# Moving three groups of weight-sum transfers later in GpSimd's program, in a hybrid model's forward pass

## The chip, the cores and the metric

The kernel runs on one core of a Trainium2 chip. The metric is the device time of one execution in microseconds (us), as a median of several runs. Engines are named as in the profile: PE (TensorE) and PEld (its weight loads), DVE (VectorE), ACT (ScalarE), POOL (GpSimd) and SP (SyncE). Each engine works through its own instruction queue in order and meets the others at semaphores.

## The reference

A forward pass of 512 tokens (528 with 16 meta tokens), width 1024, in float32. Cut to its order:

```python
h = concat(meta_tokens, x)
# layer 0: differential + forgetting attention, then squared-ReLU MLP
# layer 1: retention, then squared-ReLU MLP
h = layer_norm(ALPHA * h + mixer(h));  h = layer_norm(ALPHA * h + square(relu(h @ w1)) @ w2)
# second block
proj = rmsnorm(x) @ w_in
score = einsum(relu(q_idx . k_idx), w_idx);  sel = top_k(score, 128)     # of the causal keys
p = softmax(q_lat . c_kv[sel] * scale + rel_bias[bucket(dist)])          # 16 heads
y_att = (p @ c_kv[sel] -> w_uv) @ w_att_out
y_ssm = gated_norm(ssd_scan(silu(conv(xbc)), dt, a)) @ w_ssm_out
x = x + (sigmoid(g_att) * y_att + sigmoid(g_ssm) * y_ssm) @ w_out
x = x + (silu(gate) * val) @ w_ffn_down          # gate, val = conv(rmsnorm(x) @ w_ffn_up)
return rmsnorm(x)
```

## The kernel before

**Weights and products.** SP streams all weights from HBM in chunks of 512 KB (`raw`, a ring of four slots). ACT rounds each chunk to its high part (`w_hi`, `split_hi`, line 359), DVE makes the rest (`w_lo`, `split_lo`, line 367), and PE computes three products of high and low parts for one float32 product. The table `STAGES` fixes the order of all stages.

**Weight sums.** Stages whose names begin with `seven` multiply 2 x 2 blocks with seven products in place of eight. For that they need sums of weight blocks, four blocks of 128 x 512 for each pair of chunks. POOL makes them ahead of time with DMAs from HBM to HBM into `weight_sums`: `sums_copy` (four copies), `sums_of_two` (two accumulating DMAs, which wait for the copies of this group and for all sums of the group before), `sums_of_three` and `sums_of_four` (one accumulating DMA each, which wait for the one before). There are ten groups, `SUM_GROUPS` 0 to 9. Groups 7, 8 and 9 (`FFN_SUMS`, +1 and +2) hold 6, 7 and 7 pairs; one copy or add moves 1536 or 1792 KB. They serve `sevenf`, the last and longest stage, whose stream on SP waits for all of them (`stream_seven`); it begins at about 2430 us.

**POOL's program** is `even_loads`, `ret_loads`, `dsa_loads`, `ssm_loads`, `ffn.pool`, in this order. Groups 0 to 6 are made in the first two. `ret_loads` ends with group 7 whole and the copies of group 8, behind a wait for the start of `down1b` (about 1475 us). `dsa_loads` loads five small tables, makes the sums of group 8, copies group 9, waits for `line_kept`, stores the line of relative biases (`bias_line`), writes it 16 times skewed (`bias_skewed`), waits, loads the bias of four heads (`near_load`, `bias_near`), and makes the sums of group 9.

Then POOL takes part in the sparse attention. It waits for `selected`, which DVE signals when the selection mask `select` is made, copies the far part of it into `combo` (line 2231, 4 copies), and adds `select` and `bias_near` into `combo` for each of 8 pairs of heads, 4 query blocks and 2 halves (line 2242, 64 adds).

**Sparse attention on the other engines.** There are 32 steps `s` (8 head pairs of 4 query blocks). In step `s` PE computes scores (`d_scores`), DVE adds `combo` to them (`d_bias`, line 2504), ACT takes the exponential (`d_exp`, 2512), DVE divides (2520), PE transposes (2531, for step s - 2) and multiplies with the values (2550, s - 4):

```python
def d_scores(pe, s):
    if s >= 2:
        pe.wait_ge(d_biased, 2 * (s - 1))
def d_bias(dve, s):
    dve.wait_ge(combo_ready, p + 1)
```

Products of the next stages (`kept_pe`, line 2285) are written into PE's program: nine whole tiles ahead of the sparse attention, and 24 pieces of three more between its steps, the first in step 1. The order is fixed. `idle_products` (line 1134) are multiplications whose result nobody uses.

**After it** POOL loads the gate (`gate`, 2 MB, line 2249), which DVE needs for the first tile of `att_out` (line 2624). `ssm_loads` follows: it waits for the end of that stage, stores `merged`, waits for `acum_ready`, stores `acum_row` and waits for it (`acum_out`), and then loads kept tiles as each state-space group ends (line 2676).

Of the kernel before, what the change touches and what calls it, by code (L numbers as in the profile page):

```python
# [53 lines left out]
FIRST_CHUNK, FIRST_TILE, FIRST_SOURCE, FIRST_PAIR = {}, {}, {}, {}  # L54
# [145 lines left out]
def program(nc, x_in, weights, params, tables, lam_in, w_uk, w_uv, rel, line, skewed, cum_dram, acum_dram, merged_dram, kept_dram, gate_dram, sums_dram, out):  # L200
    with ExitStack() as ctx:
# [3 lines left out]
        def sem(name):  # L205
            return ctx.enter_context(nc.semaphore(name))
# [38 lines left out]
        chunk_done = sem("chunk_done")  # L245
# [6 lines left out]
        def tiles_out(eng, tile):  # L252

            for s in range(2):
                wait(eng, evicted[s], (tile - s + 1) // 2)
# [66 lines left out]
        def copy_one(pool, part, which):  # L322
            row, half = ((1, 0), (0, 0), (1, 0), (0, 1))[which]
            pool.dma_start(sums_at(part, which), quarters(part, row, half)).then_inc(sums_copied, 16)

        def sums_copy(pool, group):
            for part in SUM_GROUPS[group]:
                for which in range(4):
                    copy_one(pool, part, which)
# [18 lines left out]
        FFN_SUMS = len(SUM_GROUPS) - 3  # L348

        SUM_PARTS = (sums_copy, sums_of_two, sums_of_three, sums_of_four)  # L350
# [1410 lines left out]
        def ret_loads(pool):  # L1761

            for part in SUM_PARTS:
                part(pool, 2)
            for h, name in ((2, "down0a"), (3, "down0b")):
                pool.wait_ge(chunk_done, FIRST_CHUNK[name])
                for part in SUM_PARTS:
                    part(pool, 1 + h)
            for h in range(RET_HEADS):
                if h == 0:  # L1770
                    pool.wait_ge(norm_lo, ln01.lo_at)
                else:
                    pool.wait_ge(ret_decayed, 5 * h)
                a, b = TABLE["decay"] + h * SEQ, TABLE["decay_meta"] + h * SEQ
                pool.dma_start(decay[:], tables[:, a:a + SEQ]).then_inc(decay_in, 16)
                pool.dma_start(decay_meta[:], tables[0:META, b:b + SEQ]).then_inc(decay_in, 16)
                pool.wait_ge(chunk_done, FIRST_CHUNK[("sevenr1", "ro0", "ro1", "ret_out1")[h]])
                for part in ((sums_copy,), (sums_of_two,), (sums_of_three, sums_of_four), ())[h]:
                    part(pool, 5)
            for name, parts in (("ret_out1", SUM_PARTS[:2]), ("down1a", SUM_PARTS[2:])):  # L1780
                pool.wait_ge(chunk_done, FIRST_CHUNK[name])
                for part in parts:
                    part(pool, 6)
            pool.wait_ge(chunk_done, FIRST_CHUNK["down1b"])
            for part in SUM_PARTS:
                part(pool, FFN_SUMS)
            sums_copy(pool, FFN_SUMS + 1)

        class Retention(Halves):

# [13 lines left out]
            def part(self, h, i, row, half):  # L1804

                kind, n = self.pairs(h)[i]
                skip = META if kind in "qg" and half == 0 else 0
                start = half * HALF - (META if kind in "qg" and half else 0)
                buf = {"q": rq, "k": rk, "v": v_raw, "g": rg}[kind]
                return buf[:, 2 * n + row, start:start + HALF - skip], slice(skip, HALF)  # L1810
# [384 lines left out]
        def sel_cols(i):  # L2195

            a = P * i * (i + 1) // 2
            return slice(a, a + P * (i + 1))

        def dsa_loads(pool):  # L2200
            pool.wait_ge(norm_lo, rms_mix.lo_at)
            for dst, src in ((bucket[:], tables[0:32, TABLE["bucket"]:TABLE["bucket"] + 640]), (rel_sb[:], rel),
                             (wuk[:].rearrange("p a n -> p (a n)"), w_uk), (wuv[:].rearrange("p a n -> p (a n)"), w_uv),
                             (dsa_causal[:], tables[:, TABLE["causal"]:TABLE["causal"] + P])):
                pool.dma_start(dst, src).then_inc(dsa_loaded, 16)
            for part in SUM_PARTS[1:]:
                part(pool, FFN_SUMS + 1)
            sums_copy(pool, FFN_SUMS + 2)
            pool.wait_ge(line_kept, 1)
            pool.dma_start(line, line_rel[:]).then_inc(line_out, 16)  # L2210
            pool.wait_ge(line_out, 16)
            for h in range(ATT_HEADS):
                src = bass.AP(tensor=line.tensor, offset=h * 640 + 256, ap=[[0, P], [1, 384]])
                dst = bass.AP(tensor=skewed.tensor, offset=h * SKEW + 256, ap=[[641, P], [1, 384]])
                pool.dma_start(dst, src).then_inc(skew_out, 16)
            pool.wait_ge(skew_out, 16 * ATT_HEADS)

            def near_load(h):
                if h >= 4:
                    pool.wait_ge(combo_ready, 8 * (h // 2 - 1))  # L2220
                src = bass.AP(tensor=skewed.tensor, offset=h * SKEW + 383, ap=[[640, P], [1, 2 * P]])
                pool.dma_start(bias_near[:, h % 4], src).then_inc(near_in[h % 4], 16)
            for h in range(4):
                near_load(h)
            for part in SUM_PARTS[1:]:
                part(pool, FFN_SUMS + 2)
            pool.wait_ge(selected, 1)
            for half in range(2):
                for i in (2, 3):
                    far = slice(sel_cols(i).start, sel_cols(i).stop - 2 * P)  # L2230
                    nc.gpsimd.tensor_copy(combo[:, half, far], select[:, far])
            for k in range(ATT_HEADS // 2):
                for i in range(QT):
                    for half in range(2):
                        h, p = 2 * k + half, 2 * (QT * k + i) + half
                        stop = sel_cols(i).stop
                        near = slice(stop - min(2, i + 1) * P, stop)
                        if i == 0:
                            pool.wait_ge(near_in[h % 4], 16 * (h // 4 + 1))
                        if k:  # L2240
                            pool.wait_ge(d_biased, p - 7)
                        nc.gpsimd.tensor_tensor(combo[:, half, near], select[:, near],
                                                bias_near[:, h % 4, 2 * P - (near.stop - near.start):2 * P], ALU.add).then_inc(combo_ready, 1)
                for h in (2 * k + 4, 2 * k + 5):
                    if h < ATT_HEADS:
                        near_load(h)
            pool.wait_ge(mixed_lo, KT)
            pool.wait_ge(gate_out, 16)
            pool.dma_start(gate[:].rearrange("p k n -> p (k n)"), gate_dram).then_inc(gate_in, 16)

        def keep_tiles(act, name, dst, func=ACT.Copy, scale=1.0, rows=P, n=None):

# [422 lines left out]
        def kept_back(pool, dst, n, done):  # L2675
            pool.dma_start(dst[:, 0:4], kept_dram[n:n + 4].rearrange("t p n -> p t n")).then_inc(done, 16)
# [6 lines left out]
        def ssm_loads(pool):  # L2683
            tiles_out(pool, FIRST_TILE["dt"])
            nc.gpsimd.memset(conv_in[:, :, 0:3], 0.0).then_inc(zeroed, 1)
            nc.gpsimd.memset(dt_one[:], 1.0).then_inc(zeroed, 1)
            pool.dma_start(tri[:], tables[:, TABLE["tri"]:TABLE["tri"] + P]).then_inc(ssm_loaded, 16)
            pool.dma_start(merged_dram, merged[:].rearrange("p k n -> p (k n)")).then_inc(merged_out, 16)
            pool.wait_ge(acum_ready, 1)
            pool.dma_start(acum_dram, acum_row[:]).then_inc(acum_out, 16)  # L2690
            pool.wait_ge(acum_out, 16)
            for g in range(1, SSM_GROUPS):
                if g < SSM_GROUPS - 1:
                    pool.wait_ge(u_norm, 4 * g)
                    kept_back(pool, z_buf, 4 * (g - 1), z_in)
                else:
                    pool.wait_ge(u_lo_s, 4 * g)
                    kept_back(pool, gates, 8, gates_in)
            pool.wait_ge(merged_out, 16)
            pool.wait_ge(u_hi_s, 4 * SSM_GROUPS)  # L2700
            pool.wait_ge(u_lo_s, 4 * SSM_GROUPS)
            pool.dma_start(merged[:].rearrange("p k n -> p (k n)"), merged_dram).then_inc(merged_in, 16)
# [998 lines left out]
```

## Time and profile before

| | |
|---|---|
| median of 3 runs | 2767.29 us (2766.21 to 2769.98) |
| profiled execution | 2766.21 us |
| its span in the trace | 2764.4 us |
| PE busy | 2672.8 us, 97% |
| DVE busy | 1674.8 us, 61% |
| ACT busy | 1287.2 us, 47% |
| POOL busy | 185.0 us, 7% |
| mean granted clock of PE | 0.995 |

The span is the stretch between the first and the last instruction. Matmuls are pipelined, so a busy PE is not PE at its peak. Issuing a DMA or waiting on a semaphore is not busy time.

### The profile page before, as it was taken

The numbers are of one execution on the slowest core, as the hardware profiler recorded it, in microseconds if no ns is written. First come the engines' busy times: TensorE is split into PE (matmuls) and PEld (weight loads), VectorE is DVE, ScalarE is ACT, GpSimd is POOL, SyncE is SP. The second block draws the span as 40 slices with busy tenths as digits, with TensorE's granted clock in tenths as the row PEclk, the third lists the DMA queues.
The fourth block names the chain that finished last, engine by engine and source line by source line (L and its number), as shares of the span: only waits on it lengthen the run. The fifth ranks groups of instructions, "written<-read, shape, count | busy, mean of one in ns | idle before, by whom it ended". The sixth has DMA issues, their size and how long they took to land.

```text
span 2764.4 us, 43060 instructions
## 1 busy us (share of the span) xinstructions
PE 2672.8 (97%) x16783; PEld 2274.9 (82%) x16783; DVE 1674.8 (61%) x2880; ACT 1287.2 (47%) x2071; POOL 185.0 (7%) x238
## 2 busy tenths in 40 slices
PE   7999999999999999999999999988999999999998
PEld 6887799999998797779898776755877777799996
DVE  3444487265565455477265536774489986687784
ACT  3456456153354253356153434354355554475561
POOL 1110100000000000000000012141000000000000
PEclk9999999999999999999999999998999999999999
DMA  9985746958656564746558889911433342255551
GB/s 347 208 201 112 186 91 198 238 171 240 147 164 196 141 171 131 230 106 187 150 163 243 240 191 263 244 39 58 141 95 118 108 127 101 71 175 159 153 168 61
DMA packets 188060, 451.52 MB, mean 163 GB/s; under 512 B 15064, under 2 KB 31448, under 8 KB 187232
## 3 DMA queue, kind: packets, MB, share of 16 engines
q1 hardware_dynamic: 108656, 265.34, 29.8%
q0 software_dynamic: 60128, 167.78, 26.0%
q10 hardware_dynamic: 19088, 15.80, 2.0%
q8 instruction: 130, 2.13, 0.3%
q14 instruction: 58, 0.48, 0.1%
HBM read 439.29 MB, written 159.51 MB: 217 GB/s over the span
## 4 chain that ended last, share of the span: by engine, by line
PE 80%; DVE 9%; ACT 5%; issue 3%; DMA 1%; POOL 0%; ACTq 0%; DVEq 0%; POOLq 0%
PE ps L396 29%; PE ps L1496 24%; PE ps L545 5%; PE ps L3262 4%; PE ps L2285 2%; PE ps L1937 2%; PE ps L903 2%; PE ps L2082 2%; PE ps L1964 2%; PE ps L782 2%; DVE w_lo L367 2%; ACT w_hi L359 1%; PE ps L869 1%; PE ps L1913 1%; PE ps L2531 1%
## 5 line engine op out<-in xcount | busy, mean ns | idle before, releaser
L367 DVE TENSOR_TENSOR w_lo<-raw,w_hi 128x1024 fp32r<-128x1024 f32 x502 | 614.0, 1223 | 485.6 <-ACT w_hi L359 484.4
L359 ACT ACTIVATE w_hi<-raw 128x1024 fp32r<-128x1024 f32 x502 | 529.8, 1057 | 517.7 <-PE ps L396 301.1
L1496 PE MATMUL ps<-x_hi,w_hi 128*128 128x264 f32 (+1 forms) x1120 | 317.4, 283 | 2.2 <-DVE rg L1877 0.7
L1496 PE MATMUL ps<-x_hi,w_lo 128*128 128x264 f32 (+1 forms) x1120 | 316.4, 283 | 0.0
L1496 PE MATMUL ps<-x_lo,w_hi 128*128 128x264 f32 (+1 forms) x1120 | 316.0, 282 | 0.0
L396 PE MATMUL ps<-x_hi,w_hi 128*128 128x512 f32 (+1 forms) x704 | 255.9, 380 | 31.8 <-DVE w_lo L367 17.2
L396 PE MATMUL ps<-x_lo,w_hi 128*128 128x512 f32 (+1 forms) x704 | 251.6, 374 | 0.0
L396 PE MATMUL ps<-x_hi,w_lo 128*128 128x512 f32 (+1 forms) x704 | 250.5, 373 | 0.0
L1496 PEld LDWEIGHTS ps<-x_hi,w_hi 128*128 128x128 f32 x1120 | 210.8, 188 | 7.2 <-issue 4.5
L1496 PEld LDWEIGHTS ps<-x_hi,w_lo 128*128 128x128 f32 x1120 | 211.1, 188 | 0.0
L1496 PEld LDWEIGHTS ps<-x_lo,w_hi 128*128 128x128 f32 x1120 | 210.6, 188 | 0.4
L396 PE MATMUL ps<-h_hi,w_hi 128*128 128x264 f32 (+1 forms) x768 | 205.7, 322 | 0.0
L396 PE MATMUL ps<-h_lo,w_hi 128*128 128x264 f32 (+1 forms) x768 | 205.2, 322 | 0.0
L396 PE MATMUL ps<-h_hi,w_lo 128*128 128x264 f32 (+1 forms) x768 | 204.5, 320 | 0.0
L396 PEld LDWEIGHTS ps<-x_hi,w_hi 128*128 128x128 f32 x704 | 128.7, 190 | 68.1 <-DVE w_lo L367 25.0
L396 PEld LDWEIGHTS ps<-x_hi,w_lo 128*128 128x128 f32 x704 | 128.6, 190 | 24.0
L396 PEld LDWEIGHTS ps<-x_lo,w_hi 128*128 128x128 f32 x704 | 128.5, 190 | 23.5 <-issue 1.0
L396 PEld LDWEIGHTS ps<-h_lo,w_hi 128*128 128x128 f32 x768 | 127.6, 188 | 11.6 <-issue 0.2
L396 PEld LDWEIGHTS ps<-h_hi,w_lo 128*128 128x128 f32 x768 | 127.8, 189 | 11.2
L396 PEld LDWEIGHTS ps<-h_hi,w_hi 128*128 128x128 f32 x768 | 127.1, 188 | 11.6 <-issue 0.2
L545 PE MATMUL ps<-x_hi,w_hi 128*128 128x264 f32 x352 | 110.9, 315 | 0.0
L545 PE MATMUL ps<-x_hi,w_lo 128*128 128x264 f32 x352 | 100.4, 285 | 0.0
(492 smaller groups left out, 5899.0 us busy)
## 6 DMA issues: line engine op xcount, KB each, us to landing
raw<-in_weights SPq DMA_DIRECT2D x257, 512.0 KB
raw<-weight_sums SPq DMA_DIRECT2D x280, 256.0 KB
weight_sums<-in_weights POOLq DMA_DIRECT2D x36, 1536.0 KB, 19.1
raw<-in_weights SPq DMA_DIRECT2D x210, 256.0 KB
weight_sums<-in_weights POOLq DMA_DIRECT2D x12, 2048.0 KB, 32.2
weight_sums<-in_weights POOLq DMA_DIRECT2D x12, 1792.0 KB, 22.6
weight_sums<-weight_sums POOLq DMA_DIRECT2D x12, 1536.0 KB, 14.9
weight_sums<-weight_sums POOLq DMA_DIRECT2D x4, 2048.0 KB, 20.9
```

Source lines behind the costliest of these rows:

```text
L359: nc.scalar.activation(w_hi[:, s], raw[:, s], ACT.Copy).then_inc(hi_ready, 1)
L367: nc.vector.tensor_tensor(w_lo[:, s], raw[:, s], w_hi[:, s], ALU.subtract).then_inc(lo_ready, 1)
L396: last = nc.tensor.matmul(o[:, h, :], w[:, s, k], a[:, k0 + k, cols], start=start and k == 0 and n == 0, stop=stop and k == nk - 1 and n == 2)
L545: last = nc.tensor.matmul(ps[:, 2 + h, 0:HALF], a[:, g % RING, w], b[:, k, cols], start=k == 0 and n == 0, stop=half_end and n == 2)
L782: last = nc.tensor.matmul(flat[0:n, o + a:o + b], qk[rows, qt, c:c + n], qk[rows, kt_, a:b], start=True, stop=True)
L903: last = nc.tensor.matmul(flat[rows, o:o + n], vt[0:k, group_of(p) % 2, b, col:col + wide], p_turn[0:k, p % 2, 4 if b == 0 else b - 1, 0:n ...
L1496: last = nc.tensor.matmul(out_, w[:, s, 4 * (b % 2) + k], a, start=kind in "125" and k == n == 0, stop=k == 3 and n == 2, skip_group_check ...
L1937: last = nc.tensor.matmul(flat[:, o + SEQ - w:o + SEQ], rv[0:n, b, e * P:(e + 1) * P], decayed[0:n, b, SEQ - w:SEQ], start=i == 0, stop=i ...
L1964: last = nc.tensor.matmul(ps[:, 2 * (u % 2), 0:SEQ], w[:, g % RING, 2 * f + m], a[:, f], start=f == 0 and n == 0, stop=f == 3 and n == 2)
L2082: last = nc.tensor.matmul(open_out(t)[:, 0, :], w[:, g % RING, k], a[:, k % 4], start=k == 0 and n == 0, stop=k == KT - 1 and n == 2)
L2285: last = nc.tensor.matmul(kept_out_at(n)[:, 0, :], w[:, ck % RING, k], a[:, k, META:T], start=k == 0 and i == 0, stop=k == KT - 1 and i == 2)
L3262: last = nc.tensor.matmul(out_, w[:, g % RING, n], a[:, r], start=n == 0 and m == 0, stop=n == len(rows) - 1 and m == 2)
```

## The change

The copies and sums of groups 7 and 8 are taken out of `ret_loads` and the head of `dsa_loads` and put, both groups whole and one after the other, behind the four `near_load`s and ahead of `wait_ge(selected, 1)`. Group 9's copies go behind the gate's load, its sums behind the wait for `acum_out`. All transfers are the same in number, size and source.

```diff
@@ ret_loads
                 for part in parts:
                     part(pool, 6)
-            pool.wait_ge(chunk_done, FIRST_CHUNK["down1b"])
-            for part in SUM_PARTS:
-                part(pool, FFN_SUMS)
-            sums_copy(pool, FFN_SUMS + 1)
@@ dsa_loads
                 pool.dma_start(dst, src).then_inc(dsa_loaded, 16)
-            for part in SUM_PARTS[1:]:
-                part(pool, FFN_SUMS + 1)
-            sums_copy(pool, FFN_SUMS + 2)
             pool.wait_ge(line_kept, 1)
...
             for h in range(4):
                 near_load(h)
-            for part in SUM_PARTS[1:]:
-                part(pool, FFN_SUMS + 2)
+            for group in (FFN_SUMS, FFN_SUMS + 1):
+                for part in SUM_PARTS:
+                    part(pool, group)
             pool.wait_ge(selected, 1)
...
             pool.dma_start(gate[:].rearrange("p k n -> p (k n)"), gate_dram).then_inc(gate_in, 16)
+            sums_copy(pool, FFN_SUMS + 2)
@@ ssm_loads
             pool.wait_ge(acum_out, 16)
+            for part in SUM_PARTS[1:]:
+                part(pool, FFN_SUMS + 2)
             for g in range(1, SSM_GROUPS):
```

## Rows read from the trace of the kernel before

**Rows 1.** Windows: length, busy PE, PEld, DVE, ACT, POOL; granted clock, DMA share, GB/s.
```profile
1599.00:1790.00 191.00, 190.11 (x821) 144.50 (x821) 107.02 (x210) 68.75 (x96) 31.66 (x40) 1.00 0.95 250
1790.00:1860.00 70.00, 59.43 (x424) 38.54 (x422) 48.39 (x134) 35.72 (x94) 34.52 (x57) 1.00 0.16 47
```

**Rows 2.** Waits: us in total, times, longest us.
```profile
DVE merged L2624 <- DMA gate<-gate_kept: 8.0, 1, 8.0
...
ACT w_hi L359 <- DMA raw<-in_weights: 2.3, 3, 1.8
```

**Rows 3.** POOL in order of time: start us, length us, what, [idle before].
```profile
1601.89 1.82 POOL L335 DMA_DIRECT2D weight_sums<-in_weights  x1
...
1633.30 1.69 POOL L341 DMA_DIRECT2D weight_sums<-weight_sums  x1 [27.86 <-DMA weight_sums<-in_weights]
1650.56 1.68 POOL L346 DMA_DIRECT2D weight_sums<-weight_sums  x1 [15.57 <-DMA weight_sums<-weight_sums]
...
1681.13 0.53 POOL L2210 DMA_DIRECT2D bias_line<-line_rel  x1 [25.03 <-DVE line_rel L2408]
1694.67 8.31 POOL L2215 DMA_DIRECT2D bias_skewed<-bias_line  x16 [13.01 <-DMA bias_line<-line_rel]
...
1715.70 1.80 POOL L335 DMA_DIRECT2D weight_sums<-in_weights  x1
...
1754.87 1.66 POOL L341 DMA_DIRECT2D weight_sums<-weight_sums  x1 [35.66 <-DMA weight_sums<-in_weights]
1773.63 1.68 POOL L346 DMA_DIRECT2D weight_sums<-weight_sums  x1 [17.09 <-DMA weight_sums<-weight_sums]
1789.64 1.22 POOL L2231 COPY combo<-select 128x128 f32<-128x128 f32 x4 [14.32 <-DVE select L2456]
```

**Rows 4.** PE in order of time, the third score step of sparse attention.
```profile
1792.26 0.92 PE L2493 MATMUL ps<-kv,lq 64*128 64x384 f32 x4 [0.77 <-DVE d_stat L2504]
```

**Rows 5.** POOL in order of time, steps of two groups of six pairs.
```profile
316.45 1.44 POOL L335 DMA_DIRECT2D weight_sums<-in_weights  x1 [24.58 <-DMA weight_sums<-in_weights]
...
1475.14 3.31 POOL L324 DMA_DIRECT2D weight_sums<-in_weights  x4 [149.70 <-PE ps L1496]
1506.93 1.42 POOL L335 DMA_DIRECT2D weight_sums<-in_weights  x1 [28.49 <-DMA weight_sums<-in_weights]
...
1531.46 1.38 POOL L341 DMA_DIRECT2D weight_sums<-weight_sums  x1 [21.69 <-DMA weight_sums<-in_weights]
1547.77 1.38 POOL L346 DMA_DIRECT2D weight_sums<-weight_sums  x1 [14.92 <-DMA weight_sums<-weight_sums]
```

**Rows 6.** The tile view of weight_sums, 1651 to 1660 us.
```profile
L324 POOL DMA_DIRECT2D weight_sums<-in_weights x4: 1679/1691/1705, 1651.5 to 1654.4; - x4
...
DMA to landing us min/median/max: 18.4/29.9/39.5
```

**Rows 7.** DMA queues, 1651 to 1716 us: packets, MB, share of 16 engines.
```profile
q0 software_dynamic: 3915, 12.63, 71.1%
q1 hardware_dynamic: 1152, 4.19, 18.6%
```

**Rows 8.** DMA issues of the whole span: a small store, KB, us to landing.
```profile
acum_rows<-acum_row POOLq DMA_DIRECT2D x1, 64.0 KB, 1.9
```

**Rows 9.** Windows, the stretch of sparse attention with the lowest clock.
```profile
1884.00:1900.00 16.00, 13.04 (x66) 8.75 (x66) 7.83 (x25) 6.30 (x17) 3.69 (x7) 0.68 0.00 1
```

**Rows 10.** POOL in order of time, adds that open three successive head pairs.
```profile
1853.32 0.86 POOL L2242 TENSOR_TENSOR combo<-select,bias_near 128x128 f32<-128x128 f32 x2 [2.71 <-DVE d_stat L2504]
...
1868.89 0.86 POOL L2242 TENSOR_TENSOR combo<-select,bias_near 128x128 f32<-128x128 f32 x2 [2.69 <-DVE d_stat L2504]
...
1889.69 0.87 POOL L2242 TENSOR_TENSOR combo<-select,bias_near 128x128 f32<-128x128 f32 x2 [5.12 <-DVE d_stat L2504]
```

**Rows 11.** POOL in order of time, after sparse attention.
```profile
1925.38 0.55 POOL L2249 DMA_DIRECT2D gate<-gate_kept  x1 [21.53 <-DVE att_lo L2601]
...
2095.58 0.79 POOL L2676 DMA_DIRECT2D z_buf<-streamed_kept  x1 [112.98 <-DVE xs L3059]
```

## The prediction

> **What bounds the kernel now.** I read the windows first. Up to the sparse attention TensorE is the bound: busy 190.11 of 191.00 us, although the DMA engines are 95% busy there [rows 1]. In the sparse attention that follows it is busy 59.43 of 70.00 us and the DMA share falls to 16% [rows 1]. The list of waits comes next, and the reader is to look for a compute engine that waited on a transfer: the weight stream made ScalarE wait 2.3 us in all, and the one other such wait after the opening loads is the gate's, 8.0 us [rows 2]. So the heavy traffic of the weight sums costs TensorE almost nothing where it now lies. The third view is GpSimd (POOL) in order of time [rows 3]. It does next to no arithmetic, but its queue is in order: it issues the sums' transfers, sleeps until they have landed, and at 1789.64 becomes a compute engine, adding the relative bias to the selection mask (`combo`). That copy waited only for VectorE's `selected`; the last sums transfer had been issued at 1773.63, and 14.32 us of idle were left [rows 3]. In the chain of waits the `combo` work stands on the path from 1789.64 on. The fourth view is TensorE at that point: its score step 2 waits for VectorE's biased scores (releaser `d_stat`), which wait for `combo` [rows 4].
>
> **Part 1: the removed work.** Group 7 leaves the stage of 1475 to 1548, groups 8 and 9 leave 1549 to 1775. Its cover was TensorE's products. Since no stage waited for it, removing it returns at most the 2.3 us of waits on raw weights [rows 2] plus 0.89 us (191.00 less 190.11) [rows 1]. I take 0, bounds 0 to -3.2 us.
>
> **Part 2: when the new block starts.** Groups 7 and 8, whole, stand behind the bias loads and ahead of `wait_ge(selected)`. The line store is issued at 1681.13, bound by VectorE [rows 3]. It then needed 13.0 us, being behind the copies of group 9 in the same queue; with that queue empty I price it like the store of 64 KB, 1.9 us [rows 8], so the skewed stores start at 1681.13 + 0.53 + 1.9 = 1683.6. From there to the first sums issue it took 1715.70 - 1694.67 = 21.0 us [rows 3]. The block starts at about 1704.6.
>
> **Part 3: how long it holds POOL.** Each step waits for the one before it to land.
> - Copies of group 7 (six pairs): from issue to the next step 1506.93 - 1475.14 = 31.8 us; the other such group shows 24.6 idle behind 3.3 of issuing, 27.9 [rows 5]. Taken: 30.
> - Sums of two of group 7: 1531.46 - 1506.93 = 24.5 us [rows 5]. In the selection stage, beside the gate's store, seven pairs took 1754.87 - 1715.70 = 39.2 [rows 3], so six by size 33.6. The block meets that store too. Taken: 31.
> - Sum of three: 1547.77 - 1531.46 = 16.3 us [rows 5].
> - Sum of four of group 7 together with the copies of group 8, both awaited: the same combination, one group later, was issued from 1650.56 [rows 3], its last copy at 1654.4, landing 39.5 us later [rows 6], in all 43.3 us. But now `selected` has passed at about 1790, TensorE stalls, and the weight stream with it. Of the engines' time in that stretch the stream had 18.6 against the sums' 71.1 [rows 7]; without it the work takes an estimated 0.79 of the time. The block is then at 1704.6 + 30 + 31 + 16.3 = 1781.9, so 8 us run beside the stream and 35.3 x 0.79 = 28 without it. Taken: 36, bounds 34 and 43.3.
> - Sums of two of group 8: 1633.30 - 1601.89 = 31.4 us [rows 3], times 0.79 = 24.8; the other such row has 39.2. Taken: 26.
> - Sum of three: 1650.56 - 1633.30 = 17.3 and 1773.63 - 1754.87 = 18.8 us [rows 3], times 0.79 from 13.7. Taken: 15.
> - The issue of the sum of four, 1.7 us; nobody waits for its landing.
>
> Sum: 30 + 31 + 16.3 + 36 + 26 + 15 + 1.7 = 156 us, so POOL reaches the mask copy at 1860.6 instead of 1789.64, 71 us late. Low ends: 27.9 + 24.5 + 16.3 + 34 + 24.8 + 13.7 + 1.7 = 142.9, 58 us late. High ends: 31.8 + 33.6 + 16.3 + 43.3 + 39.2 + 18.8 + 1.7 = 184.7, 100 us late.
>
> The Trainium skill ("DMA: Bandwidth & Descriptors", Anatomy of one DMA — SWDGE (gpsimd) path) fits a GpSimd transfer as 2.0 us plus bytes over 436e9. By it four copies of 1.57 MB would take 16.4 us; the trace shows 27.9 to 31.8 [rows 5] and does not agree.
>
> **Part 4: what waits behind POOL.** In its own queue the 4 copies and 64 adds into `combo`. For them VectorE waits with the first `d_bias`, and behind that with every later split of weights; ScalarE with the first exponential; TensorE with score step 2, ahead of which only one or two kept products are left, as the next pieces are written into later steps. SP stops once its four slots are full. Nothing covers the delay, so it goes whole into the end: +71 us (58 to 100).
>
> **Part 5: the clock.** A long stall can leave TensorE at the lower level (1.2 of 2.4 GHz). In the stretch with a mean granted clock of 0.68 [rows 9] a head pair took 1889.69 - 1868.89 = 20.8 us against 15.6 for the pair before it [rows 10], so one slow pair costs 5.2 us. Bounds 0 and 5.2; taken +3, as one such phase after the stall is likely but part of each pair is not TensorE's.
>
> **Part 6: group 9 moved.** Its four copies are issued behind the gate's load. That load is already awaited to the end (8.0 us [rows 2]), so each us it loses is lost to all; it stands ahead of the copies in its queue, so I take +1, bounds 0 and 5. If cover here were gone altogether, see rival C. Its adds come after `acum_out`. There POOL was idle for 112.98 us before the next load [rows 11], and the three steps need at most 39.2 + 18.8 + 1.7 = 59.7 us: free. The copies have the 57 us up to then and need 39.5 [rows 6]: free.
>
> **Sum.** 0 + 71 + 3 + 1 = +75 us. The profiled execution took 2766.21 us, 1.1 under the median of 2767.29. So 2841 on its own count and 2842 against the median. What the measurement can't tell from no change is about 0.2%, 5.5 us.
>
> **Rivals.**
> - A, the forecast: 2842, own range 2824 to 2876 (2766.2 + 58, and + 100 + 5.2 + 5). Chance 0.79.
> - B, no stall, the other side: the whole block takes less than 1789.6 - 1704.6 = 85 us because, with the stages before it emptied, transfers run at their packets' speed. Price 0, less the 3.2 us of Part 1: 2763 to 2767, not slower. It decides at 85 us of block; for every us above, one us is paid. Against it: even my low ends give 142.9. By the skill's formula above the block would take some 72 us and rival B would come true. Chance 0.05. A block of 86 to 140 us (2768 to 2823): 0.05.
> - C, the late group disturbs what comes next: if gate and copies share the engines evenly the gate lands in twice its 9.1 us or so, +9, on top of A: 2851. For it: the gate's wait is on the path [rows 2, 11]; against it: queue order. Chance 0.06.
> - D, TensorE stays slow through all eight head pairs: 8 x 5.2 = 42 in place of 3: 2881. For it: the stretch of 0.68 [rows 9]; against it: that one ended within a pair. Chance 0.05.
>
> **Numbers.** Predicted 2842. From 2822 to 2878 lies A with C, some 0.85; what is left out is B, the half-way case and D. Faster by over 0.2%: 0.01, and within 0.2%: 0.04, both from rival B. Slower: 0.95.
>
> **What would show it.** In the profile after, POOL in order of time: copies of group 7 near 1705, the second group's last issue near 1859, the first `combo` copy released by a sums transfer, not by `select`. TensorE idle for about 65 to 75 us between score steps 1 and 2, and SP, VectorE and ScalarE with it. The stages before 1790 within 3 us of now. The distance from the first `combo` copy to the gate's load: 135.7 us now, up to 139 if Part 5 holds. The gate's wait 8 to 9 us. Wrong would be: a mask copy released by `select`, a block far from 156 us, or a stall that some work fills.

## The result, and the profile after

The changed kernel takes 2840.80 us (median of 4 runs, 2836.14 to 2840.91) against 2766.75 us for the kernel before on the same chips (4 runs, 2762.10 to 2769.98): a ratio of 1.0265, 95% interval 1.0247 to 1.0283, or 74 us more. The forecast was 2842 us. The profiled execution took 2843.82 us, its span 2841.9 us; it lies 77.6 us over the profiled execution of before, and 3 us above the median of the changed kernel. Ratios and intervals are estimated from the single runs and can differ from the quotient of the medians by some hundredths of a per cent.

The windows first (length, busy PE, PEld, DVE, ACT, POOL, granted clock, DMA share, GB/s), for the stretch that answers to the end of [rows 1]:

```profile
1790.00:1870.00 80.00, 4.34 (x11) 2.13 (x13) 4.44 (x13) 2.94 (x9) 15.20 (x19) 0.51 0.88 191
1870.00:1935.00 65.00, 57.13 (x413) 37.72 (x411) 45.54 (x128) 34.11 (x90) 29.68 (x48) 1.00 0.20 54
```

In 80 us TensorE is busy 4.34 us, VectorE 4.44, ScalarE 2.94, while the DMA engines are 88% busy. The next stretch looks like the first of sparse attention before (the second row of [rows 1]). The list of waits between 1780 and 1880 us (total, times, longest) says who held whom:

```profile
DVE d_buf L2499 <- POOL combo L2236: 78.2, 1, 78.2
...
PE ps L2488 <- DVE d_stat L2499: 77.1, 1, 77.1
```

VectorE's `d_bias` waited 78.2 us once for `combo` on POOL, and TensorE's third score step 77.1 us for `d_bias`; before, the same score step waited 0.77 us [rows 4]. TensorE in order of time shows the hole: the kept piece of step 1 ends, and score step 2 stands next in its program.

```profile
1788.18 0.40 PE L2280 MATMUL ps<-x_hi,w_lo 128*128 128x512 f32 x1
1865.66 1.65 PE L2488 MATMUL ps<-kv,lq 64*128 64x384 f32 x4 [77.08 <-DVE d_stat L2499]
```

POOL in order of time (start, length, what, idle before it), to be laid beside [rows 3]:

```profile
1678.21 0.51 POOL L2203 DMA_DIRECT2D bias_line<-line_rel  x1 [79.18 <-DVE line_rel L2403]
1680.40 8.32 POOL L2208 DMA_DIRECT2D bias_skewed<-bias_line  x16 [1.68 <-DMA bias_line<-line_rel]
...
1702.05 3.29 POOL L324 DMA_DIRECT2D weight_sums<-in_weights  x4
1731.31 1.44 POOL L335 DMA_DIRECT2D weight_sums<-in_weights  x1 [25.97 <-DMA weight_sums<-in_weights]
...
1766.62 1.38 POOL L341 DMA_DIRECT2D weight_sums<-weight_sums  x1 [32.45 <-DMA weight_sums<-in_weights]
1786.51 1.38 POOL L346 DMA_DIRECT2D weight_sums<-weight_sums  x1 [18.50 <-DMA weight_sums<-weight_sums]
1787.32 4.43 POOL L324 DMA_DIRECT2D weight_sums<-in_weights  x4
1821.89 1.73 POOL L335 DMA_DIRECT2D weight_sums<-in_weights  x1 [30.13 <-DMA weight_sums<-in_weights]
...
1845.83 1.67 POOL L341 DMA_DIRECT2D weight_sums<-weight_sums  x1 [20.48 <-DMA weight_sums<-in_weights]
1861.39 1.67 POOL L346 DMA_DIRECT2D weight_sums<-weight_sums  x1 [13.89 <-DMA weight_sums<-weight_sums]
1862.35 1.91 POOL L2225 COPY combo<-select 128x128 f32<-128x128 f32 x4
```

The reader is to see three things. The line store lands in 1.68 us where it had waited 13.01 [rows 3]. From 1702.05 on each step waits for the landing of the one before it (only the copies at 1787.32 follow the sum of four at once). And the mask copy `L2225` has no releaser any more: VectorE's `selected` had long passed, and POOL comes to the copy straight from issuing the last sum.

From the line store to the mask copy it was 1789.64 - 1681.13 = 108.5 us before [rows 3], and is 1862.35 - 1678.21 = 184.1 us now: the copy is 75.6 us late. I call this the lateness. The line store itself is 2.9 us earlier, but that lead does not come from the emptied stages: it stood at 2.7 us already at the copies of group 2 (285.85 against 288.59 us), far ahead of any moved instruction. TensorE's granted clock between 160 and 170 us was 0.83 before and 1.00 after. All ten traces of this case fall into these two kinds: the seven with 0.83 there store the line at 1680.5 to 1681.1, the three with 1.00 (the change, its repetition, `e3_spread89`) at 1678.1 to 1678.4. Whether that goes with the program or with chance is not shown.

After the sparse attention, POOL again, to be laid beside [rows 11]:

```profile
1994.32 0.55 POOL L2243 DMA_DIRECT2D gate<-gate_kept  x1 [20.41 <-DVE att_lo L2596]
...
2053.10 1.77 POOL L335 DMA_DIRECT2D weight_sums<-in_weights  x1 [1.65 <-DMA acum_rows<-acum_row]
...
2103.96 1.68 POOL L346 DMA_DIRECT2D weight_sums<-weight_sums  x1 [12.61 <-DMA weight_sums<-weight_sums]
2169.95 0.81 POOL L2671 DMA_DIRECT2D z_buf<-streamed_kept  x1 [64.32 <-DVE xs L3056]
```

From the mask copy to the gate's load it took 132.0 us (135.7 before), and from the gate's load to the first load of kept tiles 175.6 us (170.2 before). In this second part a wait stands that was not there, VectorE for a block of `steps_abc`. That transfer was issued at 2106.41, 2.5 us behind the sum of four of group 9, and took 17.8 us (issues between 2106 and 2107 us: count, KB, us to landing); before, the first four of them took 5.0 to 8.5:

```profile
2124.24 0.17 DVE L3006 TENSOR_TENSOR dec_end<-steps_abc,acum_tok 128x8 f32<-128x8 f32 x1 [3.07 <-DMA steps_abc<-acum_rows]
```
```profile
steps_abc<-acum_rows ACTq DMA_DIRECT2D x1, 512.0 KB, 17.8
```

The account of the two profiled executions: -2.9 (already there) + 75.6 (hold) - 3.8 (sparse attention) + 5.4 (first state-space group) + 3.1 (the rest) = 77.5 us before rounding, the difference of the spans.

Not all of these terms belong to the change. The -3.8 us all lie between POOL's first add for the last head pair and the gate's load: 35.7 us before and 31.8 after, with the same work at another granted clock (before, then after; columns as in the windows above):

```profile
1889.69:1925.38 35.69, 31.05 (x222) 21.01 (x221) 18.73 (x62) 19.61 (x47) 5.17 (x8) 0.85 0.02 8
```
```profile
1962.48:1994.32 31.84, 26.77 (x221) 17.87 (x222) 18.73 (x62) 19.52 (x47) 5.17 (x8) 1.00 0.03 9
```

Of the 3.1 us of the rest, 2.7 lie in one stage (from POOL's load of `gates` to its load of `merged`, 73.3 us against 70.6), again with another clock (before, then after, about 42.5 us behind the load of `gates`):

```profile
2290.00:2300.00 10.00, 8.57 (x60) 6.97 (x61) 3.81 (x8) 1.33 (x2) 0.00 (x0) 1.00 0.34 105
```
```profile
2365.00:2375.00 10.00, 8.87 (x32) 6.87 (x33) 2.71 (x4) 0.75 (x2) 0.00 (x0) 0.66 0.34 105
```

And the 5.4 us are two things. The state-space step whose load came late took 18.0 us in place of 14.9, nearly all of it the wait of 3.07. The step after it took as long as before; the one after that took 16.1 in place of 13.4. The granted clock had fallen by then, after TensorE had itself idled for want of the late step's results:

```profile
2136.00:2140.00 4.00, 2.82 (x7) 2.27 (x8) 3.17 (x4) 2.47 (x4) 0.00 (x0) 0.56 0.21 68
2140.00:2144.00 4.00, 4.00 (x12) 3.12 (x11) 4.00 (x17) 1.82 (x3) 0.00 (x0) 0.58 0.67 233
```

### The profile page after: what moved, and what is told of

The parts are those of the page before. It is cut to its first block, busy times and chain, and to the rows that moved or that the text cites. A ratio compares the mean times of both kernels' runs of the same rounds, so it can differ in the third digit from the quotient of the medians.

```text
span 2841.9 us, 43059 instructions
## 1 busy us (share of the span) xinstructions
PE 2673.1 (94%) x16783; PEld 2273.7 (80%) x16783; DVE 1674.4 (59%) x2880; ACT 1285.0 (45%) x2071; POOL 185.0 (7%) x238
## 4 chain that ended last, share of the span: by engine, by line
PE 73%; DVE 10%; DMA 7%; ACT 5%; issue 3%; POOL 1%; ACTq 0%; DVEq 0%; POOLq 0%
PE ps L396 26%; PE ps L1496 23%; PE ps L545 5%; PE ps L3259 4%; DMA weight_sums<-in_weights 4%; PE ps L1933 2%; PE ps L903 2%; PE ps L2078 2%; PE ps L1960 2%; DVE w_lo L367 2%; PE ps L782 2%; DMA weight_sums<-weight_sums 1%; ACT w_hi L359 1%; DVE xs L2960 1%; PE ps L869 1%
## 5 line engine op out<-in xcount | busy, mean ns | idle before, releaser
L396 PE MATMUL ps<-x_hi,w_hi 128*128 128x512 f32 (+1 forms) x704 | 257.9, 383 | 34.1 <-DVE w_lo L367 17.3
L396 PEld LDWEIGHTS ps<-x_lo,w_hi 128*128 128x128 f32 x704 | 129.4, 191 | 23.9 <-issue 1.0
L396 PEld LDWEIGHTS ps<-h_lo,w_hi 128*128 128x128 f32 x768 | 127.6, 188 | 11.6 <-issue 0.2
L396 PEld LDWEIGHTS ps<-h_hi,w_hi 128*128 128x128 f32 x768 | 127.1, 188 | 11.6 <-issue 0.2
L2488 PE MATMUL ps<-kv,lq 64*128 64x128 f32 (+3 forms) x128 | 27.5, 510 | 77.1 <-DVE d_stat L2499 77.1
## 6 DMA issues: line engine op xcount, KB each, us to landing
weight_sums<-weight_sums POOLq DMA_DIRECT2D x4, 2048.0 KB, 20.2
```

The lines of the kernel that those rows point to most:

```text
L396: last = nc.tensor.matmul(o[:, h, :], w[:, s, k], a[:, k0 + k, cols], start=start and k == 0 and n == 0, stop=stop and k == nk - 1 and n == 2)
```

## The experiments

Two things were to be settled: whether the hold of POOL alone is the loss, or the moved transfers have a price of their own; and what the late group 9 costs. The theory was that the time over before equals the lateness. Four kernels ran first, three more and then one in answer to them.

**Group 9 alone late** (`e1_late9`). Groups 7 and 8 as before.

```diff
             for part in SUM_PARTS[1:]:
                 part(pool, FFN_SUMS + 1)
-            sums_copy(pool, FFN_SUMS + 2)
...
-            for part in SUM_PARTS[1:]:
-                part(pool, FFN_SUMS + 2)
             pool.wait_ge(selected, 1)
...
+            sums_copy(pool, FFN_SUMS + 2)      # behind the gate's load
...
+            for part in SUM_PARTS[1:]:         # behind acum_out
+                part(pool, FFN_SUMS + 2)
```

> Groups 7 and 8 stay where the kernel before has them; only group 9 is moved late, as in the change. Theory (the late group disturbs the loads of steps_abc on ScalarE's queue, which the sum of four delayed to 17.8 us in the changed kernel): 5 to 9 us over before, 2772 to 2776, with one steps_abc load of over 12 us and a wait of VectorE for it in the second state-space step. Rival (group 9 is free where it now lies, and the 8.6 us that the changed kernel lost after the gate's load come from the clock after the stall): 2765 to 2769, no wait for steps_abc.

Measured: 2764.18 us (11 runs) against 2764.03, ratio 1.0005 (0.9996 to 1.0014). Group 9 late costs nothing that can be measured; the theory's 5 to 9 us did not come. The third load of `steps_abc`, which the sum of four again preceded, took 13.9 us:

```profile
steps_abc<-acum_rows ACTq DMA_DIRECT2D x1, 512.0 KB, 13.9
```

It was issued at 2032.98 and VectorE came to its block at 2047.67, so it was in time by 0.8 us, and no wait stands in the trace. The changed kernel's took 17.8 us with the same slack. The load is late here too, but it stands at an edge.

**Groups 8 and 9 whole ahead of the mask** (`e2_block89`). Group 7 as before, nothing late.

```diff
-            sums_copy(pool, FFN_SUMS + 1)      # end of ret_loads
...
-            for part in SUM_PARTS[1:]:
-                part(pool, FFN_SUMS + 1)
-            sums_copy(pool, FFN_SUMS + 2)
...
-            for part in SUM_PARTS[1:]:
-                part(pool, FFN_SUMS + 2)
+            for group in (FFN_SUMS + 1, FFN_SUMS + 2):
+                for part in SUM_PARTS:
+                    part(pool, group)
             pool.wait_ge(selected, 1)
```

> Group 7 stays, groups 8 and 9 (seven pairs each) stand whole ahead of the wait for the selection mask, nothing is late. Theory (GpSimd's hold is paid one for one): the block lengthens from the 160 us of the changed kernel to some 178, the first mask copy comes about 93 us late, no wait for steps_abc, and with the 4 us that the sparse attention won back in the changed kernel 2850 to 2862. Rival (a part of the loss belongs to the moved traffic and not to the hold): under 2845.

Measured: 2849.70 us (5 runs), ratio 1.0307 (1.0293 to 1.0321), 85.7 us over before, just under the 2850 of the expectation. In its trace:

```profile
1681.04 0.51 POOL L2206 DMA_DIRECT2D bias_line<-line_rel  x1 [79.19 <-DVE line_rel L2405]
...
1704.89 3.86 POOL L324 DMA_DIRECT2D weight_sums<-in_weights  x4
...
1872.22 1.68 POOL L346 DMA_DIRECT2D weight_sums<-weight_sums  x1 [13.29 <-DMA weight_sums<-weight_sums]
1873.18 1.92 POOL L2228 COPY combo<-select 128x128 f32<-128x128 f32 x4
```

From the line store to the mask copy 192.1 us, so a lateness of 83.6; expected were 93, since the block took 168 us and not 178. The difference to the changed kernel, one pair more in the first group, is 8.0 us of lateness and 11.6 us of time over before; from the mask copy to the gate's load it took 134.3 us here and 132.0 there.

**The same transfers, with the waits spread** (`e3_spread89`). Both groups' copies and group 8's sums of two are begun behind the bias loads; the rest is issued between head pairs. Shown are the added lines; `False` leaves out the wait for the copies inside `sums_of_two`, which the line above it makes.

```diff
+            sums_copy(pool, FFN_SUMS + 1)
+            sums_copy(pool, FFN_SUMS + 2)
+            pool.wait_ge(sums_copied, sums_before(FFN_SUMS + 3))
+            sums_of_two(pool, FFN_SUMS + 1, False)
             pool.wait_ge(selected, 1)
...
                         near_load(h)
+                steps = {1: (sums_of_three, 1), 2: (sums_of_four, 1), 3: (sums_of_two, 2), 5: (sums_of_three, 2), 6: (sums_of_four, 2)}
+                if k in steps:
+                    part, n = steps[k]
+                    part(pool, FFN_SUMS + n)
```

> The same transfers as the kernel with groups 8 and 9 in one block, begun at the same place behind the bias loads; but only the copies and the first sums of two stand ahead of the wait for the selection mask, and the later steps are issued between the head pairs, each when the step before it has had time to land. Theory (only the hold costs): 2762 to 2772, first mask copy released by select, TensorE idle as before. Rival (transfers during the sparse attention cost by contention for SBUF or for the bias loads): 2780 or more, head pairs over 15.6 us where transfers run.

Measured: 2762.69 us (11 runs) against 2764.03, ratio 1.0000 (0.9990 to 1.0009): no loss at all. POOL in order of time:

```profile
1678.12 0.51 POOL L2207 DMA_DIRECT2D bias_line<-line_rel  x1 [79.20 <-DVE line_rel L2411]
...
1701.88 7.68 POOL L324 DMA_DIRECT2D weight_sums<-in_weights  x8
...
1770.26 2.45 POOL L337 DMA_DIRECT2D weight_sums<-in_weights  x1
1786.64 1.21 POOL L2230 COPY combo<-select 128x128 f32<-128x128 f32 x4 [13.93 <-DVE select L2459]
...
1801.96 1.76 POOL L342 DMA_DIRECT2D weight_sums<-weight_sums  x1
```

The mask copy is released by `select` again, 108.5 us behind the line store, and the sum of three at 1801.96 does not wait, as what it adds had landed. The windows show that the traffic did run beside the sparse attention:

```profile
1800.00:1815.00 15.00, 13.25 (x100) 8.51 (x98) 9.48 (x30) 7.42 (x21) 7.98 (x12) 1.00 0.78 140
...
1830.00:1845.00 15.00, 13.56 (x107) 8.73 (x104) 10.32 (x29) 8.11 (x21) 8.82 (x12) 1.00 0.88 184
```

DMA shares of 78 and 88%, where it was 16% over the sparse attention before [rows 1], and the head pairs that begin at 1804.14 and 1819.66 last 15.5 and 15.3 us. So the rival that transfers cost the sparse attention by contention falls, and the hold stands.

**Group 9 whole ahead of the mask** (`e4_block9`). Groups 7 and 8 as before.

```diff
-            sums_copy(pool, FFN_SUMS + 2)
             pool.wait_ge(line_kept, 1)
...
-            for part in SUM_PARTS[1:]:
+            for part in SUM_PARTS:
                 part(pool, FFN_SUMS + 2)
             pool.wait_ge(selected, 1)
```

> Groups 7 and 8 stay; group 9 alone stands whole ahead of the wait for the mask. Theory (cost = what the block exceeds the 85 us of slack by): block 34 + 39 + 20 + 2 = 95 us, first mask copy 6 to 12 us late, 2770 to 2779. Rival (a block ahead of the wait costs as such, about half of the 75 us for one group in place of two): 2795 to 2810.

Measured: 2771.51 us (8 runs), ratio 1.0028 (1.0017 to 1.0038), 7.5 us over before. In its trace the block runs to the issue of the sum of four at 1796.16, and the mask copy follows:

```profile
1681.00 0.55 POOL L2209 DMA_DIRECT2D bias_line<-line_rel  x1 [30.17 <-DVE line_rel L2407]
...
1704.84 3.85 POOL L324 DMA_DIRECT2D weight_sums<-in_weights  x4
...
1796.16 1.68 POOL L346 DMA_DIRECT2D weight_sums<-weight_sums  x1 [17.83 <-DMA weight_sums<-weight_sums]
1797.12 1.92 POOL L2230 COPY combo<-select 128x128 f32<-128x128 f32 x4
```

A lateness of 1797.12 - 1681.00 - 108.5 = 7.6 us. One group in the place of two costs a tenth, not a half: the block is free up to the mask's 85 us.

**Hold without transfers** (`e5_hold`). All transfers as before; POOL copies the mask again and again ahead of its first useful copy.

```diff
             pool.wait_ge(selected, 1)
+            for n in range(50):
+                nc.gpsimd.tensor_copy(combo[:, 0, :], select[:]).then_inc(line_kept, 1)
+                pool.wait_ge(line_kept, n + 2)
```

> The kernel before with all transfers where they were, but GpSimd repeats a copy of the selection mask 50 times, each awaited, between the end of the selection and its first useful mask copy. It holds GpSimd at the same place with no transfers. Theory (only the hold costs): the time over before equals the lateness of the first useful mask copy (L2230) in the trace within 5 us, whatever that is; estimated from 0.3 us for a copy of 128 columns some 1.2 to 1.8 us per turn, 60 to 90 us in all. Rival (transfers ahead of the mask copy cost something of their own): the changed kernel's 74 us would be more than its lateness of 75.6, this one's less than its own by as much.

Measured: 2829.10 us (4 runs) against 2765.00, ratio 1.0230 (1.0215 to 1.0245), 64.1 us over before.

```profile
1680.71 0.53 POOL L2210 DMA_DIRECT2D bias_line<-line_rel  x1 [26.45 <-DVE line_rel L2411]
...
1789.22 65.69 POOL L2229 COPY combo<-select 128x1280 f32<-128x1280 f32 x50 [19.12 <-DVE select L2459]
1854.97 1.21 POOL L2234 COPY combo<-select 128x128 f32<-128x128 f32 x4
```

The useful copy comes at 1854.97, 174.3 us behind the line store: a lateness of 65.8. A hold with no transfer of its own costs the same, us for us within 2 us, as one that waits for landings.

**The change once more** (`e6_change_again`).

> The changed kernel once more, with a new trace. Its first trace lost 5.4 us between the gate's load and the first load of kept tiles, where a steps_abc load of 17.8 us came 3.1 us late; in the kernel with group 9 alone late that load took 13.9 us and came 0.8 us early. If this is an edge that the load falls on by chance, the new trace shows a load of 13 to 18 us and 170 to 176 us between those two marks, and the time lies 72 to 78 us over before, 2836 to 2842. If the stall itself makes the late group worse: again about 175.6 us and a wait of VectorE for steps_abc.

Measured: 2838.01 us (5 runs), ratio 1.0264 (1.0251 to 1.0277), 73.0 us over before.

```profile
1678.42 0.51 POOL L2203 DMA_DIRECT2D bias_line<-line_rel  x1 [79.18 <-DVE line_rel L2403]
...
1861.70 1.91 POOL L2225 COPY combo<-select 128x128 f32<-128x128 f32 x4
...
1994.37 0.55 POOL L2243 DMA_DIRECT2D gate<-gate_kept  x1 [20.43 <-DVE att_lo L2596]
...
2165.28 0.81 POOL L2671 DMA_DIRECT2D z_buf<-streamed_kept  x1 [60.58 <-DVE xs L3056]
```

Lateness 1861.70 - 1678.42 - 108.5 = 74.8 us. From the gate's load to the first load of kept tiles only 170.9 us: the third `steps_abc` load took 15.7 us here, VectorE waited 0.94 us for it, and the granted clock stayed at 1.00. The 5.4 us of the first trace were one side of the edge.

**Late sums at the moment of a load** (`e7_late9_on_loads`), group 9 alone late, and

```diff
+            pool.wait_ge(abc_used, 1)
             for part in SUM_PARTS[1:]:
                 part(pool, FFN_SUMS + 2)
```

> The kernel with group 9 alone late, but its sums of two wait for the first abc_used, so that they are issued together with the third steps_abc load and not ahead of it. Theory (a steps_abc load beside two accumulating DMAs of the sums, which take some 34 us, lands late, and each us past its 14.7 us of slack is lost to VectorE and TensorE): that load takes 25 to 35 us, VectorE waits 10 to 20 us for it, 8 to 25 us over before. Rival (late transfers are hidden): within 3 us of before.

Measured: 2768.27 us (12 runs), ratio 1.0016 (1.0007 to 1.0026), 3.3 us over before, with single runs from 2764.76 to 2776.04. The load that should have taken 25 to 35 us took 7.4 and nobody waited for it:

```profile
steps_abc<-acum_rows ACTq DMA_DIRECT2D x1, 512.0 KB, 7.4
```

It had been issued at 2034.38, and the sums' DMAs at 2034.94, behind it. My expectation failed because being in flight together was not enough. The next load, behind both, took 17.2 us; it was issued at 2049.63 and needed at 2066.88, so its slack of 17.25 us just held in this trace. The profiled execution is one of the fast ones; that the load missed in the slower ones is not shown. Five of the twelve took 2771.9 us or more, and four of these have a mean granted clock of 0.993, where the others have 0.995 or 0.996.

**Late sums ahead of a load** (`e8_late9_ahead`). The same with `pool.wait_ge(y_ready, 1)`, which lets the sums of two go 11.7 us ahead of the third load.

> As the kernel whose late sums of two were issued 0.6 us behind the third steps_abc load, which then took 7.4 us; here they wait for the first y_ready instead, some 12 us ahead of that load. Theory (a steps_abc load pays when accumulating DMAs of the sums were issued ahead of it: 29 us behind two of them, 14 to 18 us behind one): the third load takes 20 to 30 us against a slack of 14.9, VectorE waits 5 to 15 us for it, 5 to 18 us over before. Rival (a late load is hidden by other work): VectorE waits but the time stays within 3 us of before.

Measured: 2777.31 us (5 runs), ratio 1.0041 (1.0027 to 1.0055). By the medians that is 12.6 us over before. Its trace, the load first and then the wait (total, times, longest):

```profile
steps_abc<-acum_rows ACTq DMA_DIRECT2D x1, 512.0 KB, 20.4
```
```profile
DVE dec_end L3010 <- DMA steps_abc<-acum_rows: 5.6, 1, 5.6
```

20.4 us against a slack of 14.8, 5.6 us of wait. The profiled execution, 2770.32 us, is the fastest of the five; the others' time beyond that is not accounted for by it. The three above 2777 us have a mean granted clock of 0.993, the other two 0.995 and 0.996. So a late group 9 is free, or nearly, only by its place: the decisive load landed 0.8 us early in `e1_late9` and 0.9 and 3.1 us late in the two traces of the change, and with the sums of two shifted ahead of it the loss is 7.5 to 15 us by the interval, of which 5.6 are seen as a wait.

| kernel | lateness in its trace, us | time over before, us |
|---|---|---|
| e3_spread89 | 0.0 | -1.3 |
| e4_block9 | 7.6 | 7.5 |
| e5_hold | 65.8 | 64.1 |
| e6_change_again | 74.8 | 73.0 |
| the change | 75.6 | 74.1 |
| e2_block89 | 83.6 | 85.7 |

All six agree within 2.1 us. The kernels with group 9 alone late have a lateness of 0.0 and lie 0.2 (`e1_late9`), 3.3 (`e7_late9_on_loads`) and 12.6 us (`e8_late9_ahead`) over before; that is the price of the loads and not of the hold.

## Why the prediction was right, and where its steps were off

**Part 1, removed work, 0: held.** The stages that lost the traffic kept their length: the line store leads by 2.9 us, of which 2.7 were there ahead of the first moved instruction. The kernel with the spread waits, which also empties those stages for group 8 and 9, gains no more than 1.3 us by the medians, with a ratio of 1.0000.

**Part 2, the start of the block: held.** 1702.05 - 1678.21 = 23.8 us behind the line store; forecast 1704.6 - 1681.13 = 23.5. That the wait of 13.0 us for the line store was the copies of group 9 ahead in the queue is shown by its fall to 1.7, and by `e1_late9`, where groups 7 and 8 had stayed and only group 9 was gone from there: 1.68 too.

**Part 3, the length of the block: right to 3%, with errors inside.** Measured, from the starts of the rows: 29.3 for the copies (forecast 30), 35.3 for the sums of two (31; bound 33.6 exceeded), 19.9 for the sum of three (16.3, to which I had given no spread), 35.4 for sum of four and copies (36), 23.9 for sums of two (26), 15.6 (15), and 1.0 to the copy (1.7), together 160.3 against 156. The sums of two and the sum of three of group 7 run beside the gate's store, issued at 1734.8, and the stores of the kept tiles from 1740.3 on; I had let that count for the first of them only, and too little. The factor 0.79 for the steps behind the standstill was good for group 8's sums of two, 23.9 where 31.4 x 0.79 is 24.8, and less so for its sum of three, 15.6 where 17.3 x 0.79 is 13.7. The Trainium skill's fit ("DMA: Bandwidth & Descriptors", Anatomy of one DMA — SWDGE (gpsimd) path) gives an estimate of 16.4 us for group 7's copies; the trace of the change shows 29.3 and does not agree.

**Part 4, nothing covers it: held.** 77.1 us of idle time of TensorE (65 to 75 was forecast, so 2 us over its upper end), and the time over before equals the lateness within 2.1 us in the table above. That a hold costs the same with and without transfers, and nothing when the same transfers are not waited for, is shown by three kernels.

**Part 5, the clock, +3: mis-sized, measured 0.6.** The granted clock did fall, and came back at once (windows, columns as above):

```profile
1796.00:1804.00 8.00, 0.00 (x0) 0.00 (x0) 0.00 (x0) 0.00 (x0) 0.00 (x0) 0.50 1.04 318
...
1868.00:1876.00 8.00, 8.00 (x50) 5.89 (x49) 7.45 (x15) 3.30 (x9) 6.59 (x11) 0.86 1.08 227
1876.00:1884.00 8.00, 6.25 (x45) 4.40 (x43) 4.01 (x13) 3.12 (x10) 2.85 (x6) 1.00 0.16 50
```

At 0.73 from 1788 to 1796, 0.50 from then on through the stall, 0.86 in the stretch of the first score steps and their idle products, 1.00 from then on. From the mask copy to the add that opens the third head pair it took 1880.50 - 1862.35 = 18.2 us against 17.5 before: 0.6 us, although single instructions were slower (the score step at 1865.66 took 1.65 us, 0.92 before [rows 4]). The step that failed is the price of one slow pair. I had read 5.2 us off the pair at 1868.89 [rows 10] and put all of it down to the clock of 0.68 [rows 9]. That stretch begins only at 1884, late in the pair, and the same pair is long in every trace, with or without a stall: 19.65 us in `e1_late9` and `e3_spread89`, at a mean granted clock of 0.91, and 20.2 to 20.9 us in the other eight, at 0.83 to 0.85. So the clock explains some 1 us between these two kinds; no trace shows the pair at 1.00. The -3.8 us further on is no merit of the stall: the kernels without one (`e1_late9`, `e3_spread89`) need 131.5 and 131.6 us from the mask copy to the gate's load, like the change's 132.0; the 135.7 of the one trace of before is the odd one, with a granted clock of 0.85 in its last 35.7 us. Rival D is out: from that add on no pair ran longer than its counterpart before.

**Part 6, group 9, +1: the gate's term held, one queue was not looked at.** The gate landed in 8.7 us (9.1 before), so nothing is lost there. VectorE still waited 7.88 us, but in this trace TensorE's product was the last to come and not the gate: "each us it loses is lost to all" was never put to the test. But I had weighed the moved sums only against POOL's own queue and the gate, not against the loads of `steps_abc`, which ScalarE issues every 13 to 24 us in that stage, the third of them with 14.7 us of slack. That is rival C's mechanism (the late group disturbs what comes next) at another place: 3.1 us of wait and 5.4 us of time in one execution, 0.9 us of wait in another, none in `e1_late9`. The Trainium skill ("DMA: Bandwidth & Descriptors", Issuing engines are not separate DMA queues) says that DMAs of all issuing engines run on the same 16 DMA engines and interleave; the trace agrees, loads that took 5.0 to 8.5 us before took 7.2 to 35.9 when they were issued behind sums still in flight.

**Rival B** needed a block under 85 us; it was 160. The forecast of 2842 lies 1 us from the measured median, and that closeness is luck: the hold was taken 5 us too short, the clock over 2 us too dear, the loads of `steps_abc` were left out, and the one trace of before was slow in the sparse attention. What was right by its reasons is the mechanism, and the size of the hold to 5 us.

The 2.7 us of the stage in front of `merged`'s load are no work of the hold either. All eight kernels of the experiments, with and without a stall, show 72.1 to 73.4 us there. The two at 72.1 have a granted clock of 0.83 in the stretch shown above, the other six and the change 0.66 to 0.68 and 72.9 us or more; only the one trace of before, at 70.6, has 1.00.

What stays open: why the clock falls in these stretches in one trace and not in another is not shown, nor what makes the long head pair long, nor where the slower executions of `e8_late9_ahead` lose the time beyond the wait of 5.6 us.

## What to carry to other kernels

An engine that issues transfers and waits for their landing is not free because it is 7% busy: everything behind those waits in its queue inherits the landing times. Ahead of an instruction on the critical path such a chain is free up to the slack (85 us here) and costs us for us beyond; to move it, either keep it shorter than the slack (one group: 7.5 us) or put only the issues there and the waits where the data has landed (no loss). When transfers are moved, look at the loads of all queues in the new place, with their slack, not only at the queue that they are issued from. And before a difference of a few us between two single traces is given a cause, compare the granted clock of both in that stretch: here it stood beside -2.7, -3.8 and +2.7 us, and a kernel without the hold (`e3_spread89`) shows all three as well.

## What the runs showed of the hardware that was not expected

What a load of 512 KB on ScalarE's queue takes beside accumulating DMAs of the sums depends on when it is issued. Before, with none in flight, the first four took 5.0 to 8.5 us. Issued up to 1.5 us behind the two sums of two, the first two loads took 23.3 and 35.9 us in the change (22.1 and 33.8 in its repetition); nobody waited for them, as they had 30 us or more. At 11.7 us behind two it was 20.4 us, at 14.7 us 17.2. Behind one sum of four it was 17.8, 15.7 and 13.9 us at 2.5, 3.6 and 3.8 us; in `e8_late9_ahead` 11.6 us at 1.3 us behind a sum of three and 12.4 at 0.5 behind the sum of four; in `e7_late9_on_loads` 7.2 and 9.1 us at 0.1 and 13.3 behind the sum of three. A load issued 0.6 us ahead of two took 7.4 us. Each figure is one load, so this is a picture and no rule.

TensorE's granted clock stood at its lower level (0.50) for more than 60 us of idle time. Work returned at 1865.7; the 8 us from 1868 show 0.86, and from 1876 on it was 1.00, at a cost of 0.6 us. A far shorter hole went with a larger loss: behind the late load in the change TensorE idled 0.78 and 2.90 us, the granted clock was 0.56 and 0.58 in the 8 us from 2136, and the step that began at 2141.58 took 2.8 us longer. In the change's second trace the second of these holes was 1.64 us, the granted clock stayed at 1.00, and nothing was lost beyond the wait itself.
